# A decoder layer on eight cores: weight transfers of 512 KB, five under way, in place of 1 MB, three under way

### What does this kernel compute?

```python
proj = x @ w_in                                   # latent q and kv, rotary key, dilated q k v, gates
y_a = mla_attention(q_a, kv_a, k_r, ...) @ w_o_mla
y_b = dilated_attention(q, k, v) @ w_o_dil
g = sigmoid(gates + b_gate)
mixed = (g[:, :, 0] * y_a + g[:, :, 1] * y_b) @ w_out
h = layer_norm(ALPHA * x + mixed, ln1_g, ln1_b)
f = square(relu(h @ w_ff1)) @ w_ff2               # 1024 x 4096 and 4096 x 1024
return layer_norm(ALPHA * h + f, ln2_g, ln2_b)
```

### What does the change do?

From `z` on a group of two units becomes two transfers of one unit each (rows of 4 KB), side by side in the same place. A group of four `ff2` units becomes two transfers of two units each. At most five transfers are under way, and each one is gated by itself on the landing of the fifth before it, where a group was gated on the group three earlier. Places, bytes, the order of units and the transfers ahead of `z` stay; so do the last three transfers of `ff2`, but for the gate.

```diff
--- before.py
+++ after.py
@@ -98,7 +98,7 @@
 LAG = 1
 NRAW, NLATE = 10, 12
 PAIR = 2 * FB
-UNDER_WAY = 3
+UNDER_WAY = 5
 PITCH = PAIR
 CARRIED = {("lora", 0): (("cols", COLS_W, 48),), ("lora", 3): (("const", CONST_W, 176),)}
 SPLITS = []
@@ -117,9 +117,12 @@
                         ("o", 0, 2 * PAIRS), ("out", 0, KD), ("ff1", 0, NFB * KD)):
     for _n in range(_lo, _hi, 2):
         _pair = [(_kind, _k) for _k in range(_n, min(_n + 2, _hi))]
-        GROUPS.append([_pair])
-GROUPS += [[[("ff2", _k) for _k in range(_n, _n + 4)]] for _n in range(0, 2 * KF - 4, 4)]
+        GROUPS.append([[_u] for _u in _pair] if _kind in ("z", "o", "out", "ff1") else [_pair])
+GROUPS += [[[("ff2", _k) for _k in range(_m, _m + 2)] for _m in (_n, _n + 2)] for _n in range(0, 2 * KF - 4, 4)]
 GROUPS += [[[("ff2", _k) for _k in range(2 * KF - 4, 2 * KF - 2)]], [[("ff2", _k)] for _k in range(2 * KF - 2, 2 * KF)]]
+
+
+IN_ORDER = [_transfer for _group in GROUPS for _transfer in _group]
 
 
 def carried_width(transfer):
@@ -434,10 +437,9 @@
                     sp.wait_ge(pv_ps, PAIRS)
                 elif SLOT[n] - NRAW in AFTER_LAST:
                     sp.wait_ge(pv_ps, 2 * PAIRS)
-                if n >= GN[("z", 0)]:
-                    for transfer in GROUPS[n - UNDER_WAY]:
-                        sp.wait_ge(*landing(transfer[0]))
                 for i, (first, width, src) in enumerate(sources(group)):
+                    if n >= GN[("z", 0)]:
+                        sp.wait_ge(*landing(IN_ORDER[IN_ORDER.index(group[i]) - UNDER_WAY][0]))
                     sp.dma_start(pair_place(SLOT[n])[:, first:first + width], src[:, 0:width]).then_inc(raw_in[SLOT[n]][i], 16)
                 if n == GN[("o", 2 * PAIRS - 1)]:
                     sp.wait_ge(unit_done, UN[("dqk", KD - 1)] + 1)
```

### What does the profiler show before the change?

How to read it: one execution, slowest core, us unless ns; L and a number is a source line. 1 busy time by engine, 2 the same in 40 slices (tenths; PEclk the granted TensorE clock), 3 DMA queues, 4 the chain that set the end, 5 groups by cost and what they waited for, 6 DMA issues and landing times.

```text
span 202.9 us, 2959 instructions; the slowest of 8 cores (200.4 to 202.9 us)
## 1 busy us (share of the span) xinstructions
PE 187.6 (92%) x1175; PEld 118.0 (58%) x1175; DVE 69.5 (34%) x135; ACT 72.7 (36%) x142; POOL 44.4 (22%) x50
## 2 busy tenths in 40 slices
PE   5989999999999999999999999899999999965871
PEld 1779898998998976734443263333333466633440
DVE  0488876669948624233211131430000000000014
ACT  2546763799546747533711130401211210000000
POOL 2113499999980018000000000000000000000000
PEclk9999999999999999999999999999999999998896
DMA  5999999999999999999999999999999999999911
GB/s 152 267 295 335 338 349 334 344 341 342 341 334 351 331 355 307 332 334 354 339 336 357 315 351 339 338 333 352 339 349 334 333 341 336 334 341 320 342 55 52
DMA packets 10254, 64.28 MB, mean 317 GB/s; under 512 B 1145, under 2 KB 1401, under 8 KB 3586
## 3 DMA queue, kind: packets, MB, share of 16 engines
q1 hardware_dynamic: 10096, 63.97, 93.6%
q10 hardware_dynamic: 146, 0.13, 0.2%
HBM read 63.84 MB, written 0.26 MB: 316 GB/s over the span
## 4 chain that ended last, share of the span: by engine, by line
PE 75%; DMA 13%; DVE 6%; ACT 3%; issue 1%; DVEq 0%; SPq 0%
PE bank L1030 28%; PE bank L986 23%; DMA raw_loads<-in_w 9%; PE bank L1080 8%; DMA raw_loads<-in_xw 4%; PE bank L981 4%; DVE weight_parts L755 2%; PE bank L1205 2%; PE bank L1179 2%; PE bank L1189 2%; PE bank L1284 1%; DVE kv_then_probabilities L792 1%; PE bank L1226 1%; PE bank L1241 1%; PE bank L1248 1%
## 5 line engine op out<-in xcount | busy, mean ns | idle before, releaser
L755 DVE TENSOR_TENSOR weight_parts<-raw_loads,weight_parts 128x1024 fp32r<-128x1024 f32 (+2 forms) x25 | 30.0, 1221 | 12.1 <-ACT weight_parts L557 12.0
L986 PE MATMUL bank<-weight_parts,x_t 128*128 128x288 f32 (+1 forms) x168 | 30.7, 336 | 0.2 <-DVE weight_parts L755 0.2
L986 PEld LDWEIGHTS bank<-weight_parts,x_t 128*128 128x128 f32 x168 | 26.5, 188 | 3.1 <-DVE weight_parts L755 0.4
L557 ACT ACTIVATE weight_parts<-raw_loads 128x1024 fp32r<-128x1024 f32 (+2 forms) x25 | 22.9, 938 | 14.3 <-PE bank L986 7.0
L890 DVE BATCH_NORM_STATS2 bn_statistics<-bank 128x6 f32<-128x256 f32 x2 | 0.9, 432 | 62.2 <-PE bank L1080 62.2
L1030 PE MATMUL bank<-raw_loads,h_t 128*64 128x512 f32 x80 | 18.1, 595 | 0.0
L986 PE MATMUL bank<-x_t,weight_parts 128*128 128x384 f32 x96 | 18.1, 336 | 0.0
L986 PEld LDWEIGHTS bank<-x_t,weight_parts 128*128 128x128 f32 x96 | 17.0, 188 | 0.7
L674 ACT ACTIVATE deviation<-deviation,eps 128x1 f32<-128x1 f32 x2 | 0.6, 294 | 44.5 <-DVE deviation L898 44.5
L1030 PE MATMUL bank<-raw_loads,x_own 128*64 128x512 f32 x64 | 14.9, 597 | 0.0
L1080 PE MATMUL bank<-raw_loads,hidden_t 128*64 128x256 f32 x80 | 10.9, 432 | 4.2 <-DMA raw_loads<-in_w 4.2
(11 more groups left out here) (187 smaller groups left out, 259.0 us busy)
## 6 DMA issues: line engine op xcount, KB each, us to landing
raw_loads<-in_w SPq DMA_DIRECT2D x30, 1024.0 KB, 9.5
late_raw_loads_of_ring<-in_w SPq DMA_DIRECT2D x12, 1024.0 KB, 9.2
late_raw_loads_of_x<-in_w SPq DMA_DIRECT2D x4, 1024.0 KB, 9.6
late_raw_loads_of_values<-in_w SPq DMA_DIRECT2D x4, 1024.0 KB, 9.8
raw_loads<-in_w SPq DMA_DIRECT2D x4, 512.0 KB, 14.1
late_raw_loads_of_keys<-in_w SPq DMA_DIRECT2D x2, 1024.0 KB, 9.0
raw_loads<-in_xw SPq DMA_DIRECT2D x3, 512.0 KB, 13.5
raw_loads<-in_xw SPq DMA_DIRECT2D x2, 672.0 KB, 16.4
```

The costliest lines, as they stand in the source:

```text
L557: ins = nc.scalar.activation(high, src, copy)
L755: nc.vector.tensor_tensor(dst, src, high.bitcast(F32), ALU.subtract).then_inc(signal, 1)
L986: ins = nc.tensor.matmul(out_, stationary(s), moving(m), start=first and n == 0, stop=last and n == 2)
```

### How fast was the old version?

| what | before |
| --- | --- |
| time, median of 3 runs (lowest, highest) | 220.0 us (205.98, 220.4) |
| time of the profiled execution | 205.08 us |
| its span, slowest core | 202.9 us |
| TensorE matmuls busy | 187.6 us (92%) |
| DMA moved, mean rate | 64.28 MB, 317 GB/s |
| DMA packets, of which under 8 KB | 10254, 3586 |
| share of the chain that ended last | PE 75%, DMA 13%, DVE 6% |

### What happened to the run time?

New time over old: 1.0124, so slower.

The kernel after the change takes 209.27 us (median of 6 runs, 208.73 to 220.32). The undisturbed runs give 1.0124 times the kernel before, with a 95% interval of 1.0079 to 1.0169: slower, by 1.2%. They are 208.73 to 210.03 us after and 205.88 to 206.62 us before. It is 205.8 us after (6 runs, 205.5 to 206.1) and 201.8 us in the profiled execution of the kernel before.

What follows compares the result with a forecast made beforehand. From the gates on, transfers were taken to bound the kernel, with TensorE nearly matched. 205.98 us less 1.0 at the end, plus 0 to 1.2 of overhead, gave likeliest 205.4 us, range 202.5 to 208.5 us.

Steps and rivals of the forecast that it cites:

- What bounds the kernel: From the gates on, transfers bound the kernel at 342 to 343 GB/s, DMA share 1.00; TensorE is nearly matched.
- Smaller pieces run at the same rate: Late transfers half as large, in 4 KB rows, keep their rate: 0, at most 1% of 115 us, 1.2 us.
- A fixed cost for each of the 47 added transfers: Rival, on the queues: 0.1 us each adds 4.7 us, 210.5 us; slower by over 2% had chance 0.10.
- 2.5 MB under way are enough: Load queues: 2 MB stay under way after each landing, before and after, about 6 us of work; queues don't run empty.
- Landing: Late transfers: 9.5 us to land with 3 MB ahead, about 7.5 us with 2.5 MB, freeing nothing the end waits for.
- A gain of 1.0 us at the end: At the last megabytes, TensorE's first 8 matmuls run while the second half lands: up to 1.0 us saved.

### Why was the prediction wrong?

The prediction was 205.4 us, in a range of 202.5 to 208.5 us, with a gain of 1.0 us at the end and a cost near zero for the transfers. Measured were 209.27 us, and a ratio of 1.0124 (1.0079 to 1.0169). Spans below are means over the cores that were granted a full clock (above 0.95).

**What bounds the kernel: right.** The transfers were said to bound it, with TensorE nearly matched. The DMA share stays at 1.00 from 40 to 190 us in both kernels. The rate falls from 338.8 to 330.0 GB/s (mean of eight cores), and at about 177 us TensorE runs out of landed weights; its normalization at the end starts at 201.84 us instead of 197.74 us.

**Smaller pieces run at the same rate: the step that failed.** It was put at 0, at most 1.2 us, because the kernel before moves 340 GB/s from 20 to 40 us, with transfers of 512 to 672 KB listed as issued early. Most of that stretch is the wrong one. The issues with rows of 4 to 5.9 KB (those of `x` and the first weights, `xw`, and the four of `dv`, 7.1 MB in all) come first: the slices up to 20 us hold 5.3 MB, and the rest is in by about 25 us. From then to 40 us the rows on the bus are largely of 8 KB again. While the small rows moved, the kernel before shows less up to 20 us, but about as much from 20 to 25 us (core 4; over all eight cores 308 to 360 GB/s, mean 338):

```profile
8.00:12.00 4.00, 3.44 (x22) 3.02 (x22) 2.90 (x6) 2.58 (x5) 0.30 (x2) 1.00 1.04 316
12.00:16.00 4.00, 3.85 (x22) 3.20 (x21) 2.60 (x5) 1.72 (x4) 0.88 (x3) 1.00 0.97 309
16.00:20.00 4.00, 4.00 (x25) 3.63 (x24) 4.00 (x7) 2.71 (x6) 1.44 (x2) 1.00 1.01 328
20.30:25.00 4.70, 4.70 (x27) 4.14 (x26) 3.78 (x7) 3.70 (x7) 1.85 (x3) 1.00 1.00 338
28.00:40.00 12.00, 12.00 (x71) 10.87 (x70) 8.72 (x9) 6.39 (x13) 11.33 (x9) 1.00 1.01 340
```

The loss from 338.8 to 330.0 GB/s is 2.6%, less than such short stretches differ among themselves, so none of them could have settled the question, at 0 or at anything else. The term was also counted over 115 us only, and the lower rate acts from 40 us on, over some 150 us.

The main cause of the measured loss is the cut of each 8 KB row into two pieces of 4 KB. With that cut alone, and transfers of 1 MB, three under way, as before, the cores with a full clock took 204.5 us instead of 202.1 us: 2.4 us, forecast as 0, of the 3.7 us that the whole change costs them (205.8 us, in another session). With pieces of 2 KB they took 211.0 us. With transfers of 512 KB out of blocks of 512 KB, but rows of 8 KB, they took 202.0 us. The Trainium skill, "DMA: Bandwidth & Descriptors", section "Why small descriptors are slow (HBM only)", gives such a mechanism: on trn2 each packet carries a fixed overhead inside the DMA engine, of about 3 cycles. The runs agree in direction; the size, an estimate of 6.4 to 7.9 ns for each added piece in an engine's time, comes from the spans here. That this overhead is what slows the stream is not shown.

**A fixed cost for each of the 47 added transfers: rightly left at zero.** It was named as the strongest way to a slower time, 0.1 us for each on the queues, 210.5 us (205.98 + 4.7 is 210.7); no row stood behind the 0.1 us. The time came near that, but by the pieces: with 47 more transfers of 512 KB, five under way, each gated by itself, but rows of 8 KB, the kernel took 205.51 us, and the cores with a full clock 202.0 us, against 202.1 us before. The Trainium skill, same page, section "Rules for kernel authors", says of two transfers to disjoint partition halves that they share the same engines and serialize, so that splitting brings nothing; this kernel, split into even and odd partitions, agrees: no gain and no loss.

**2.5 MB under way are enough: right with rows of 8 KB, perhaps 1 us off with 4 KB.** The argument was that 2 MB remain under way at each landing in both kernels. With six under way (3 MB) instead of five, the cores with a full clock went from 205.8 to 204.7 us, and the rate from 330.0 to a mean of 332.5 GB/s; with eight they took 205.4 us. These are three sessions, and the kernel before gave 201.8, 202.1 and 202.5 us beside them, so the loss was 4.0, 2.6 and 2.9 us. This term is about 1 us with some doubt, and why depth should matter only beside small pieces is open. Landing was forecast at 7.5 us and took 8.0 us; in proportion, 9.5 us with 3 MB make 7.9 us with 2.5 MB.

**A gain of 1.0 us at the end: some 0.4 us of it in the trace, none in the time.** TensorE did start on the first half of a megabyte while the second was landing. From the last wait for such a megabyte to the normalization it took 4.14 us and not 4.55 us. The rest didn't come: TensorE now reached the last transfers of all, which the change left whole, before they had landed, and waited 0.24 us. All of it moved with the stream: that megabyte was waited for until 197.70 us instead of 193.19 us, 4.5 us longer. No run isolates the gain: the kernels that kept rows of 8 KB throughout or transfers of 1 MB also kept the wait for a whole megabyte.

### What carries over to other kernels?

In a kernel whose loads run at a DMA share of 1.00, halving a contiguous row is not free, even from 8 KB to 4 KB: here it cost 1.7% of the rate and 2.4 us, whereas halving the transfer by partitions and keeping the row cost nothing. That split gave no finer landing here, though, since TensorE waited for both halves: each of its matmuls takes all 128 partitions. So price a finer landing against the rate before cutting the row. To read a rate off a stretch, add up the bytes from the start and see which transfers are on the bus in it: in the deep early queue most transfers landed 13 to 19 us after their issue. And see how much such stretches differ among themselves before you read an effect of 2% off one.

### What did the runs show that was not expected?

- 4 KB taken out of rows of 8 KB are much slower than 4 KB rows that lie one after another: the cores with a full clock took 211.2 us against 205.8 us (8.7 us and 4.0 us over the kernel before beside each), at the same packets and transfers, with 306 to 328 GB/s by core, where in the kernel after they lie at 329 to 331. The cause is open.
- The lower rate isn't even. After the change three stretches of 10 us carry much of it, on all eight cores (294 to 329 GB/s). The kernel after, core 0:

```profile
60.00:70.00 10.00, 10.00 (x69) 9.08 (x68) 7.03 (x14) 7.47 (x11) 0.79 (x1) 1.00 1.02 313
100.00:110.00 10.00, 10.00 (x76) 3.85 (x72) 0.69 (x1) 2.02 (x5) 0.00 (x0) 1.00 0.99 311
130.00:140.00 10.00, 9.46 (x45) 3.28 (x46) 2.46 (x7) 2.86 (x7) 0.00 (x0) 1.00 0.99 340
150.00:160.00 10.00, 10.00 (x48) 3.35 (x46) 0.00 (x0) 1.67 (x3) 0.00 (x0) 1.00 1.00 311
```

  The means over eight cores in the three low ones, the lowest of 15 such stretches, are 311, 319 and 311 GB/s, against 339, 342 and 341 before: worth 10 x (339/311 - 1) + 10 x (342/319 - 1) + 10 x (341/311 - 1) = 2.6 us of the 4.0 us (150 x (338.8/330.0 - 1)) that the stream loses from 40 to 190 us. With six under way they lie in the same places (304, 324 and 310), with eight the first and the third do (308 each) and the second comes 10 us later (310); with pieces of 4 KB in 1 MB transfers only the first is there (312). So a fixed cost for each piece is an average and not the whole mechanism; what makes these stretches slow stays open.
